# Gates taken into each expert's output, norms and the last store by token tiles

### What is the reference?

```python
# first block, layers 0 and 1
h = rms_norm(x, ffn_norm_g[l]) * (1 + scale) + shift
x = x + gate * ec_moe(h, router_w[l], ...)      # gate: 1024 numbers, the same for all tokens
# after both layers
x = rms_norm(x, final_norm_g)                    # x * rsqrt(mean(x * x) + EPS) * g
# second block
hl = rmsnorm(xl, norm1_g) * (1.0 + sc1_l) + sh1_l
xl = xl + g1_l * (mixers(hl) @ w_out)
hl2 = rmsnorm(xl, norm2_g) * (1.0 + sc2_l) + sh2_l
xl = xl + g2_l * moe(hl2, ...)
return rmsnorm(xl, final_g)
```

### What was edited?

The gate is no longer multiplied into the summed update. Each expert's output is multiplied by it on VectorE as it leaves PSUM (before, it was copied, in the third layer by ScalarE), so that the update is one add (`add_tile`). For this the gate is laid out as the output is: parts of the partitions hold parts of the 1024 columns (`gate_half`), and both of its products run at the first expert instead of at the first and the sixteenth. The norms after the first two expert layers and the two at the ends of the blocks take square, root and reciprocal tile by tile; the last norm of each block multiplies by the reciprocal and the gain in one instruction. The transposes go tile by tile. The output is stored in two transfers.

```diff
+ROOTS_BEFORE = (0, 1, 2, 4, 5, 7, 9, 11)
...
-                last.then_inc(S("scattered2"), 1)
+                    if T == NT - 1 or e == E:
+                        last.then_inc(S("scattered2"), 1)
...
-            norm(7)
+            for T in range(NT):
+                squared(T, 13, T == 0)
+                rooted(T, 15)
...
-                sc_.wait_ge(S("piece_used"), n + 6)
-                act_(ye3, ps[:, 7, :], ACT.Copy).then_inc(S("ye3_ready"), 1)
...
+        def dve_block2(dve, v, link, norm_by_tiles, root_of, hT_out, gate_sum, update_x, update_tile, add_tile, router):
-            norm(4)
             dve.wait_ge(S("last_gain"), 16)
-            dve.wait_ge(S("xn_act"), 5)
-            dve.wait_ge(S("xn_dve"), 5)
             for T in range(NT):
-                then(dve, v.tensor_tensor(x[:, T, :], xn[:, T, :], last_gain[:, :], ALU.mult),
-                     "x_ready")
-            norm(5)
+                root_of(4, T)
+                then(dve, v.scalar_tensor_tensor(x[:, T, :], x[:, T, :], rstd[:, T:T + 1], last_gain[:, :],
+                                                 op0=ALU.mult, op1=ALU.mult), "x_ready")
+            norm_by_tiles(5)
...
-                update_x(lambda T: ps[:, 2 * T:2 * T + 2, :])
+                for T in range(NT):
+                    dve.wait_ge(S("scattered2"), E + 1 + T)
+                    add_tile(T, ps[:, 2 * T:2 * T + 2, :])
...
-            norm(7)
+                for T in range(NT):
+                    update_tile(T, acc[:, T, :].unsqueeze(1), "routed_chain")
             dve.wait_ge(S("last_gain"), 32)
-            dve.wait_ge(S("xn_act"), 9)
-            dve.wait_ge(S("xn_dve"), 7)
             for T in range(NT):
-                v.tensor_tensor(xn[:, T, :], xn[:, T, :], last_gain[:, :], ALU.mult)\
-                    .then_inc(S("out_ready"), 1)
...
+            dve.wait_ge(S("gate_bias"), 16 * 6)
+            dve.wait_ge(S("gate_ps"), GATE_ROW[5])
+            v.tensor_tensor(gate[0:ROOM, 0:512], ps[0:ROOM, 0, :], gate[0:ROOM, 0:512], ALU.add)
+            then(dve, v.tensor_tensor(gate[ROOM:P, 0:512], ps[ROOM:P, 1, :], gate[ROOM:P, 512:D], ALU.add), "gate_ready")
...
+                dve.wait_ge(S("piece_used"), n + 6)
+                v.tensor_tensor(ye3, ps[:, 7, :], gate[:, 0:512], ALU.mult).then_inc(S("ye3_ready"), 1)
...
-            sp.wait_ge(S("out_ready"), 2)
-            sp.dma_start(A["out"].rearrange("(t p) f -> p t f", p=P), xn[:, :, :]).then_inc(S("stored"), 16)
-            sp.wait_ge(S("stored"), 16)
+            for T in range(NT):
+                sp.wait_ge(S("out_ready"), T + 1)
+                sp.dma_start(A["out"].rearrange("(t p) f -> p t f", p=P)[:, T, :], xn[:, T, :]).then_inc(S("stored"), 16)
+            sp.wait_ge(S("stored"), 32)
...
-                pe.wait_ge(S("xn_act"), norms + 1)
-                pe.wait_ge(S("xn_dve"), norms + 1)
-                for b in range(4):
-                    for j in range(2):
-                        for T in range(NT):
+                for T in range(NT):
+                    pe.wait_ge(S("xn_dve" if T else "xn_act"), norms + 1)
+                    for b in range(4):
+                        for j in range(2):
                             c = 2 * b + j
                             last = tr(ps[:, bank0 + b, P * (2 * j + T):P * (2 * j + T) + P],
                                       dealt(xn[:, T, :])[:, c // 4, c % 4])
-                    last.then_inc(S("hT_ps"), 1)
+                        if T:
+                            last.then_inc(S("hT_ps"), 1)
...
-                    if e in (0, 15):
-                        if e:
-                            pe.wait_ge(S("xe_dve"), 28 * layer + 28)
-                        if layer == 0 and e:
-                            pe.wait_ge(S("filter_out"), e - 1)
-                        mm(ps[:, 6, :], wide[:, 0, e // 15, :], gate_rows[:, site, :], True, True)\
-                            .then_inc(S("side_ps"), 1)
+                    if e == 0:
+                        mm(ps[:, 6, :], wide[:, 0, 0, :], gate_rows[:, site, :], True, True).then_inc(S("side_ps"), 1)
                     pe.wait_ge(S("hid_ready"), layer * E + e + 1)
                     for b in range(2):
                         last = tr(ps[:, 7, SEQ + P * b:SEQ + P * b + P], hid[:, b:SEQ:2])
...
                         last = tr(ps[:, 4, SEQ + P * T:SEQ + P * T + P],
                                   onegate_e[:, c % 2, T, u].rearrange("p a c -> p (a c)"))
                     last.then_inc(S("spread_ps"), 1)
+                    if e == 0:
+                        pe.wait_ge(S("gate_added"), 2 * layer + 1)
+                        mm(ps[:, 6, :], wide[:, 0, 1, :], gate_rows[:, site, :], True, True).then_inc(S("side_ps"), 1)
...
+            def norm_by_tiles(k, scale):
+
+                table_for(ACT.Sqrt)
+                for T in range(NT):
+                    sc_.wait_ge(S("x_ready"), 2 * k - 1 + T)
+                    act_(tmp[:, T, :], x[:, T, :], ACT.Square, accum_out=ss[:, T:T + 1]).then_inc(S("squares"), 1)
+                    sc_.wait_ge(S("squares"), 2 * k + 1 + T)
+                    act_(root[:, T:T + 1], ss[:, T:T + 1], ACT.Sqrt, bias=eps, scale=1.0 / D).then_inc(S("root"), 1)
+                if scale:
+                    scaled(k)
...
+            def root_of(k, T):
+
+                t = slice(T, T + 1)
+                dve.wait_ge(S("squares"), 2 * k + 1 + T)
+                link(v.tensor_scalar(inv[:, t], ss[:, t], 1.0 / D, EPS, ALU.mult, ALU.add))
+                dve.wait_ge(S("root"), ROOTS_BEFORE[k] + 1 + T)
+                inverse(link, v, rstd[:, t], root[:, t], inv[:, t], ss[:, t], lambda ins: then(dve, ins, "rstd"))
+
+            def norm_by_tiles(k):
+
+                for T in range(NT):
+                    root_of(k, T)
+                v.tensor_scalar(xn[:, 1, :], x[:, 1, :], rstd[:, 1:2], None, ALU.mult).then_inc(S("xn_dve"), 1)
...
+            def gate_half(layer, site, half):
+
+                dve.wait_ge(S("side_ps"), 8 * layer + half + 1)
+                dve.wait_ge(S("gate_bias"), 16 * (site + 1))
+                for j in (2 * half, 2 * half + 1):
+                    r = slice(32 * j, 32 * j + 32)
+                    ins = v.tensor_tensor(gate[r, 0:SEQ], ps[r, 6, SEQ * (j % 2):SEQ * (j % 2) + SEQ],
+                                          gate[r, SEQ * j:SEQ * j + SEQ], ALU.add)
+                then(dve, ins, "gate_added")
+
+            def add_tile(T, bank):
+
+                n = bank.shape[1]
+                x_ = x[:, T, :].rearrange("p (n f) -> p n f", n=n)
+                then(dve, v.tensor_tensor(x_, bank, x_, ALU.add), "x_ready")
...
+                    if e == 0:
+                        gate_half(layer, site, 0)
                     if e == 0:
                         columns_out(late)
                         columns_out(late + 1)
...
                         bias_and_gains(late, late + 2, [(5, (5, 1)) if layer else (2, (2, 0))])
                     dve.wait_ge(S("spread_ps"), layer * E + e + 1)
                     v.tensor_copy(spread, ps[:, 4, SEQ:2 * SEQ]).then_inc(S("spread_ready"), 1)
+                    if e == 0:
+                        gate_half(layer, site, 1)
                     if u == 0 and c < 3:
                         weigh(c + 1)
                     dve.wait_ge(S("piece_used"), n + 12)
-                    v.tensor_copy(ye, ps[:, 7, 0:SEQ]).then_inc(S("ye_ready"), 1)
+                    v.tensor_tensor(ye, ps[:, 7, 0:SEQ], gate[:, 0:SEQ], ALU.mult).then_inc(S("ye_ready"), 1)
                     if layer == 0 and e:
                         dve_filters(dve, v, link, e - 1)
                 dve.wait_ge(S("scattered"), (layer + 1) * E)
-                update_x(lambda T: ps[:, 0:4, SEQ * T:SEQ * T + SEQ])
+                for T in range(NT):
+                    add_tile(T, ps[:, 0:4, SEQ * T:SEQ * T + SEQ])
...
-            norm(2)
+            norm_by_tiles(2)
```

More of the change, by code:

```diff
@@ L975, in pe_block2 @@
                 context(q)
-            transposed_norm(4, 5, 0)
+            transposed_norm(4, 4, 0)
             h_ready(4)
@@ L1250, in pe_block2 @@
             mm(ps[:, 4, 2 * E:3 * E], ones, mask[:, 1], False, True).then_inc(S("rank_ps"), 1)
-            pe.wait_ge(S("xn_act"), 8)
+            pe.wait_ge(S("xn_act"), 7)
             pe.wait_ge(S("onehot3_ready"), 1)
@@ L1398, in act_block2 @@
         def act_block2(sc_, act_, norm, hT_out, table_for):
-            norm(4)
-            norm(5)
+            norm(4, False)
+            norm(5, True)
             hT_out(4, 4, SITE5, 1, 0)
@@ L1422, in act_block2, with squared, rooted @@
             act_(lam2, lam2, ACT.Exp).then_inc(S("aside_done"), 1)
-            def squared(T):
-                table_for(ACT.Sqrt)
-                sc_.wait_ge(S("x_ready"), 11 + T)
+            def squared(T, ready=11, change=True):
+                if change:
+                    table_for(ACT.Sqrt)
+                sc_.wait_ge(S("x_ready"), ready + T)
```

(68 more changed lines are left out.)

### What did one profiled run look like?

How to read it: one execution, slowest core, us unless ns; L and a number is a source line. 1 busy time by engine, 2 the same in 40 slices (tenths; PEclk the granted TensorE clock), 3 DMA queues, 4 the chain that set the end, 5 groups by cost and what they waited for, 6 DMA issues and landing times.

```text
span 1780.0 us, 25847 instructions
## 1 busy us (share of the span) xinstructions
PE 1372.6 (77%) x11312; PEld 745.6 (42%) x11312; DVE 433.2 (24%) x984; ACT 238.4 (13%) x491; POOL 25.7 (1%) x46
## 2 busy tenths in 40 slices
PE   7999666765766689797666666656699877999996
PEld 4655332332323244445332323322346645655553
DVE  1664211013100032643000101000036564211112
ACT  2122000010000021522000000000022323100011
POOL 1000000000000000000000000000020000000000
PEclk9998778788878789998798888787899997999998
DMA  9998999999999997969999999999961303899995
GB/s 376 354 361 311 427 423 426 424 426 424 425 424 427 423 390 259 408 233 399 424 426 423 426 424 427 424 426 424 420 223 68 142 12 107 347 421 421 421 421 216
DMA packets 89486, 640.13 MB, mean 360 GB/s; under 512 B 8509, under 2 KB 8509, under 8 KB 43297
## 3 DMA queue, kind: packets, MB, share of 16 engines
q1 hardware_dynamic: 85712, 625.85, 85.7%
q0 software_dynamic: 3664, 12.64, 2.0%
HBM read 637.40 MB, written 1.96 MB: 359 GB/s over the span
## 4 chain that ended last, share of the span: by engine, by line
DMA 47%; PE 45%; DVE 4%; ACT 2%; issue 1%; SPq 0%; DVEq 0%; ACTq 0%
PE ps L2062 43%; DMA ring<-in_moe_w_up 30%; DMA ring<-in_moe_w_down 13%; DMA ring<-in_ada_w 3%; PE ps L2065 2%; DMA ring<-in_fc_w_in 2%; ACT work L2437 1%; DVE x L2694 1%; DVE tmp L2692 1%; ACT tmp L2437 0%; ACT xn L2437 0%; SPq L290 0%; ACT hT L2437 0%; DVE x L1557 0%; DVE work L1640 0%
## 5 line engine op out<-in xcount | busy, mean ns | idle before, releaser
L2062 PE MATMUL ps<-ring,work 128*32 128x256 f32 (+2 forms) x7728 | 766.6, 464 | 324.6 <-DMA ring<-in_moe_w_gate 148.2
L2062 PEld LDWEIGHTS ps<-ring,work 128*32 128x32 f32 (+2 forms) x7728 | 354.1, 132 | 714.5 <-issue 278.1
L2437 ACT ACTIVATE work<-ps 128x256 f32<-128x256 f32 (+3 forms) x188 | 89.2, 479 | 1201.2 <-PE ps L2062 1009.0
L2828 DVE TENSOR_TENSOR work<-work,ps 128x256 f32<-128x256 f32 x32 | 13.5, 421 | 626.0 <-ACT work L2437 626.0
L2062 PE MATMUL ps<-work 32*128 32x256 f32 (+6 forms) x1066 | 149.3, 443 | 15.6 <-ACT work L2437 13.7
L2062 PEld LDWEIGHTS ps<-work 32*128 32x128 f32 (+3 forms) x1066 | 86.0, 198 | 75.5 <-issue 55.6
L2062 PE MATMUL ps<-ring,hT 128*128 128x512 f32 (+1 forms) x224 | 90.6, 564 | 2.8 <-ACT hT L2437 1.7
L2062 PE MATMUL ps<-ring,condT 128*32 128x512 f32 x576 | 75.5, 635 | 7.6 <-DMA ring<-in_ada_w 7.5
L2062 PE MATMUL ps<-work,xn 128*128 128x128 f32 (+2 forms) x448 | 69.7, 310 | 3.5 <-DVE work L1837 3.3
L2062 PE MATMUL ps<-hT,ring 128*128 128x256 f32 x288 | 67.4, 395 | 4.4 <-DMA ring<-in_fc_w_in 2.7
L2065 PE MATMUL ps<-const,work 128*128 128x128 f32 (+1 forms) x392 | 62.8, 289 | 10.1 <-ACT work L2437 8.0
(11 more groups left out here) (297 smaller groups left out, 667.9 us busy)
## 6 DMA issues: line engine op xcount, KB each, us to landing
ring<-in_moe_w_gate SPq DMA_DIRECT2D x64, 2048.0 KB, 16.9
ring<-in_moe_w_up SPq DMA_DIRECT2D x64, 2048.0 KB, 17.7
ring<-in_moe_w_down SPq DMA_DIRECT2D x128, 1024.0 KB, 15.9
ring<-in_moe_w SPq DMA_DIRECT2D x102, 1024.0 KB, 10.6
ring<-in_ada_w SPq DMA_DIRECT2D x72, 1024.0 KB, 14.3
ring<-in_w_in SPq DMA_DIRECT2D x10, 1024.0 KB, 16.6
ring<-in_fc_w_in SPq DMA_DIRECT2D x6, 1024.0 KB, 15.7
ring<-in_attn_w_qkv SPq DMA_DIRECT2D x6, 1024.0 KB, 19.9
```

Of the source, the lines that this page charges most:

```text
L2062: return pe.matmul(out, lhsT, rhs, start=start, stop=stop, skip_group_check=True)
L2437: return nc.scalar.activation(out, in_, f, **kw)
L2828: v.tensor_tensor(hid, act, ps[:, 5, 0:SEQ], ALU.mult).then_inc(S("hid_ready"), 1)
```

### What were the times without the change?

| | before |
|---|---|
| time, median of three runs | 1783.56 us |
| the profiled execution: its own time, and its span | 1781.83 us, 1780.0 us |
| PE busy | 1372.6 us (77%) |
| VectorE (DVE) busy | 433.2 us (24%) |
| ScalarE (ACT) busy | 238.4 us (13%) |
| HBM traffic over the span | 640.13 MB, 360 GB/s on average |
| GB/s in the 15th to 19th of 40 slices (44.5 us each, from 623 us) | 390 259 408 233 399 |
| the chain that ended last | DMA 47%, PE 45%, DVE 4%, ACT 2%, issue 1% |

### What happened to the run time?

The edit hardly moved the run time (-0.29%).

Over 20 runs each, the changed kernel takes 1782.68 us (1770.85 to 1789.11) and the kernel before 1785.97 us (1783.09 to 1792.83). The ratio is 0.9971, with a 95% interval of 0.9960 to 0.9982: a gain of 5.2 us (3.2 to 7.1); the two medians alone differ by 3.3 us. That is a gain within the bound of 0.5%, smaller than the 8.2 us forecast (8.4 less 0.2). The measured median lies 3.2 us above the predicted range; 2.4 us of the distance come from the kernel before itself, whose three runs ahead of the prediction had a median of 1783.56 us.

A forecast was written before the change was run, and what follows sets the result against it. The prediction took the chain of waits at three expert-stage ends as the bound, counting what else PE must do there. Gains of 2.9 + 0 + 5.5 = 8.4 us, less 0.2, gave 1775.4 us, range 1771.5 to 1779.5.

The forecast's parts named there:

- 8.2 us forecast (8.4 less 0.2): Whole kernel: 2.9 us after first experts, 0 after second, 5.5 at the end, less 0.2 for the added gate product.
- the predicted range: Time of the whole changed kernel: 1771.5 to 1779.5 us around 1775.4 us.
- The forecast for this place: Kernel end, last scatter to store: 5.1 us earlier by the shorter chain, about 0.5 us more by a half-size last store.
- the chain that the forecast put at 7.0 us: Kernel end: add 1.2, square and root 1.4, reciprocal steps 0.9, scaling 1.2, second tile's small steps 1.0, its scaling 1.2.
- The zero forecast after the second experts: About 5 us freed there counts zero: PE runs the context product without a gap, waiting only 0.20 us for the tile.
- The warning: Last experts: VectorE waits for each second product; PE held up 1 us in each of 17 experts gives about 1792 us.
- a gain of about 2.9 us: After the first experts: scaled tile at about 641.5 instead of 644.81, so PE starts the transposes at 641.8.
- should carry to the end: The gain of about 2.9 us after the first experts reaches the kernel's end, because the weights' ring is full.
- The weights' ring is full behind it: Behind the first experts' seam: read from the slice after it moving 259 GB/s, its neighbours about 400.
- The 2.7 us forecast for these parts: Everything but the end: 2.9 us gained after the first experts less 0.2 for the added gate product.

### Why was the prediction partly right and partly wrong?

The main cause of the measured gain of 5.2 us is the end of the kernel. With the third layer and the end changed alone the ratio to the kernel before was 0.9972; with everything but these changed it was 1.0001. In the traces the way from the last scatter to the end of the span fell from 17.51 to 11.95 us.

The forecast for this place was 5.1 us for the shorter chain and 0.5 us for the smaller last store, 5.6 us together, and 5.56 us were read. That the sum fits so well is partly luck, for its two terms were both off. From the last scatter to the issue of the last store the gain was 4.2 us: the chain that the forecast put at 7.0 us (its terms add up to 6.9) took 7.9 us, counted from the middle of the scatter as the forecast counts it. From that issue to the end of the span the gain was 1.3 us instead of 0.5.

The zero forecast after the second experts was right, and for its reason. TensorE has its 14.7 us context product to do there, in the order of its program, and the norm finishes under it whether it takes longer or not. With 3.7 us of added VectorE work there the ratio was still 0.9970.

The warning, that VectorE's scaling of each expert's output could hold TensorE up by 1 us in each of 17 experts, did not come true: from the start of the first of these experts to the last scatter it took 249.12 us before (1513.37 to 1762.49) and 249.46 us after (1516.69 to 1766.15).

The step that failed is the one after the first experts: "a gain of about 2.9 us", which "should carry to the end". Its size was wrong first. The prediction asked when TensorE could begin the transposes, and took the weights of the product behind them as present: "The weights' ring is full behind it". It read that from a slice of the page that moves 259 GB/s. But this slice begins at 667.5, some 17 us behind the start of the attention product, and the slice with the seam itself moves 390 GB/s. The ring was not that far ahead: with the end put back and the rest changed, the transposes started without any wait and the attention product then waited 3.07 us for its weights, for which it had not waited with the old seam. Two thirds of that wait come from GpSimd: the update releases three loads (769 KB), with the change 5.7 us after the experts' last weights instead of 8.2. With these loads held back the wait was 1.03 us and the product came 2.05 us sooner. The Trainium skill, "DMA: Bandwidth & Descriptors", section "Issuing engines are not separate DMA queues", says that transfers started by different engines run on the same 16 DMA engines and interleave. The trace agrees, by those 2.05 us. Between the experts' last weights and the attention product the traces show 14.4 to 14.9 us with the change and 16.5 us without it: 1.6 to 2.1 us gained instead of 2.9. With the loads held back it was 12.9 us, a gain of 3.6.

Then even the 1.6 to 2.1 us are not seen in the time. The kernel with everything but the end changed took 1.0001 times the kernel before (0.9986 to 1.0016). The 2.7 us forecast for these parts (2.9 less 0.2 for a gate product that moves to the first expert, which no run measured alone) would be 0.9985, just outside that interval; 2 us are inside, though its middle is zero. The work behind does not swallow a delay: with 9.9 us added ahead of that update the kernel took about 9 us more. The profiles suggest a clock. From the attention product to the 27.2 us product that follows:

| kernel | us | mean granted clock |
|---|---|---|
| before | 124.40 | 1.00 |
| the end alone changed | 124.96 | 1.00 |
| changed | 125.97 | 0.99 |
| all but the end changed | 127.16 | 0.99 |
| the same, GpSimd's loads held back | 126.36 | 0.99 |
| changed, later update after the first experts | 126.34 | 0.97 |
| changed, later update after the second experts | 126.40 | 0.97 |

Each of the five executions with the new seam lost 1.0 to 2.8 us here against the two with the old one, which is about what the seam had gained. Why the clock fell in these five and not in the two is open: TensorE had waited less for the scaled tile in four of them (0 to 1.57 us, against 2.23 and 3.01), but in the fifth it had waited 9.20 us, and this one lost as much. One execution each is little. In the third layer's mixer the same instructions took 204.69 us in the kernel before and 210.83 us with everything but the end changed, and 28 of its matmuls took 5.83 us before and 9.10 us both in the changed kernel and with the end alone changed. So it is shown that the seam as changed gives about 2 us at most in the traces, instead of 2.9, and that no gain stands out in the time. Whether the clock took the rest, or the timed runs are too few to show it, stays open.

The predicted time was also built on a median of three runs, 1783.56 us, while 20 runs of the same kernel gave 1785.97 us; 2.4 us of the miss come from there. A range of 8 us was narrow for a kernel whose own runs spread over 10 us before and 18 us after the change.

### What carries over to other kernels?

Shortening a chain between two stages pays only as far as the next thing the following stage needs: ask for each product behind it when its weights land, and which loads the earlier signal will send in ahead of them. At the end of a kernel there is nothing behind, and what is cut from the chain there reaches the time: 5.6 us in the trace, 5.0 us in the time of the kernel with the end alone changed. Where a stage boundary has other TensorE work in program order, as the context product here, a faster norm is worth nothing, and the row of that product shows this before any run.

### What was not expected of the hardware?

Identical instructions, untouched by the change and begun within 0.01 us of the same moment in two executions, ran at a mean granted clock of 1.00 in one and 0.56 in the other over 7 us, and took 5.83 and 9.10 us. TensorE had done the same just before in both: eight matmuls in 1.08 us, then a wait of 0.65 us. Such dips move single profiles by more than this change is worth: the profiled spans of the kernel with the end alone changed (1782.5 us) and of the kernel before (1780.0 us) stand in the wrong order, while their timed runs give a ratio of 0.9972.
